# First norm of a hybrid decoder trunk: mean squares from a copy of x with tokens as rows

## What was changed

Every core gets the same tokens a second time as `x_rows`, with tokens as rows (4 MB), loaded in four pieces of two tiles (128 tokens each). ScalarE squares each tile of rows and accumulates along the row, which gives one sum per token on its partition. Logarithm and exponential then act on 128 x 8 numbers. VectorE multiplies the identity by each column of these roots (`spread`), TensorE multiplies a float32 matrix of ones by the eight results, within strip 2, and ScalarE copies what comes out into `rstd`. Gone are the squares of the feature tiles, GpSimd's seven additions, the split of the sum into two parts and the four matmuls behind the first pair of strips. GpSimd's first three loads (`kcext`, `cmask`, `eye`) no longer follow its additions.

```diff
@@ sync: order of loads
+            load(2)
+            for i in range(QT // 2):
+                if i == 3:
+                    load(3)
+                sp.dma_start(rows[:, 2 * i:2 * i + 2, :], x_rows[2 * i * P:(2 * i + 2) * P, :].rearrange(
+                    "(t p) d -> p t d", p=P)).then_inc(rows_in[i], 16)
...
-            for n in range(2, N):
+            for n in range(4, N):
                 load(n)
@@ gpsimd
-            for k in range(1, KT):
-
-                pool.wait_ge(squared, k + 1)
-                before = sq[:, 0, :] if k == 1 else acc[:]
-                nc.gpsimd.tensor_tensor(acc[:], before, sq[:, k % 4, :], ALU.add).then_inc(accumulated, 1)
-                pool.wait_ge(accumulated, k)
@@ scalar
-                if k >= 4:
-
-                    act.wait_ge(accumulated, max(k - 4, 1))
-                nc.scalar.activation(sq[:, k % 4, :], m.H[:, k, :], ACT.Square).then_inc(squared, 1)
+
+            def row_squares(tiles):
+                for t_ in tiles:
+                    if t_ % 2 == 0:
+                        act.wait_ge(rows_in[t_ // 2], 16)
+                    nc.scalar.activation(rows[:, t_, :], rows[:, t_, :], ACT.Square,
+                                         accum_out=means[:, 0, t_:t_ + 1]).then_inc(squared, 1)
 
             def root():
+                act.wait_ge(made, 4)
+                act.wait_ge(squared, QT)
+                nc.scalar.activation(means[:, 1, :], means[:, 0, :], ACT.Ln, bias=m.eps[:, 0:1],
+                                     scale=1.0 / D).then_inc(rooted, 1)
+                act.wait_ge(rooted, 1)
+                nc.scalar.activation(means[:, 2, :], means[:, 1, :], ACT.Exp, scale=-0.5).then_inc(rooted, 1)
+
+            def keep_root():
                 act.wait_ge(summed, 1)
-                nc.scalar.activation(lnv[:], strip_psum(m, 3), ACT.Ln, bias=m.eps[:, 0:1], scale=1.0 / D).then_inc(rooted, 1)
-                act.wait_ge(rooted, 1)
-                nc.scalar.activation(rstd[:], lnv[:], ACT.Exp, scale=-0.5).then_inc(rooted, 1)
+                nc.scalar.copy(rstd[:], strip_psum(m, 3)).then_inc(rooted, 1)
...
-            act.wait_ge(accumulated, KT - 1)
-            nc.scalar.copy(acc_hi[:], acc[:]).then_inc(acc_high, 1)
+            row_squares(range(6))
             split(2)
+            row_squares(range(6, QT))
             root()
+            keep_root()
             for n in range(2, N):
                 split(n + 1)
@@ vector
                 if n == 0:
-                    dve.wait_ge(rooted, 2)
+                    dve.wait_ge(rooted, 3)
...
-            dve.wait_ge(acc_high, 1)
-            nc.vector.tensor_tensor(acc_lo[:], acc[:], acc_hi[:].bitcast(F32), ALU.subtract).then_inc(acc_low, 1)
             split(2)
+            dve.wait_ge(made, 4)
+            dve.wait_ge(rooted, 2)
+            for t_ in range(QT):
+                nc.vector.tensor_scalar(spread[:, t_, :], m.ident[:], means[:, 2, t_:t_ + 1], None,
+                                        ALU.mult).then_inc(spread_out, 1)
@@ tensor
+            def spread_roots():
+                pe.wait_ge(spread_out, QT)
+                for t_ in range(QT):
+                    last = nc.tensor.matmul(strip_psum(m, 3)[:, t_ * P:(t_ + 1) * P], ones32[:], spread[:, t_, :],
+                                            start=(t_ % 4 == 0), stop=(t_ % 4 == 3))
+                last.then_inc(summed, 1)
...
-                        last = strip_products(nc, out, m.WHI[:, slot], m.WLO[:, slot], m.XH, m.XL, KT, columns(job))
+                        for k in range(KT):
+                            last = strip_tile_products(nc, out, m.WHI[:, slot], m.WLO[:, slot], m.XH, m.XL, k, KT,
+                                                       columns(job))
+                            if n == 2 and k == KT - 3:
+                                spread_roots()
...
-            pe.wait_ge(rounded, 1)
-            pe.wait_ge(acc_low, 1)
-            pe.wait_ge(made, 4)
-            for part in (acc_hi, acc_lo):
-                for cols in EVERY.parts:
-                    last = nc.tensor.matmul(strip_psum(m, 3)[:, cols], m.ones[:], part[:, cols], start=(part is acc_hi),
-                                            stop=(part is acc_lo))
-            last.then_inc(summed, 1)
@@ kernel: inputs of a core
-        arrays.append({"x": features_first(shifted), **places(core), **recent_tables(core), **shared})
+        arrays.append({"x": features_first(shifted), "x_rows": shifted, **places(core), **recent_tables(core), **shared})
```

More of the change, by code:

```diff
@@ L1763, with recent_front @@
 PSUM_SLOTS = 3
-def recent_front(nc, m, buf, tag, x, gains, place, nsa_in, nsa_gate, gate_b, cmp_strips, cmp_w2, cmp_pe, tables):
+def recent_front(nc, m, buf, tag, x, x_rows, gains, place, nsa_in, nsa_gate, gate_b, cmp_strips, cmp_w2, cmp_pe, tables):
     t = SEQ * 4
@@ L1777, in recent_front @@
     assert o <= big + 6 * t
-    lnv = m.at(f"flnv{tag}", big + 6 * t, [P, SEQ])
     gel = m.at(f"fgel{tag}", big + 6 * t, [P, 2, GROUPS * NCP])
@@ L1781, in recent_front @@
     rstd = m.at(f"frstd{tag}", big + 7 * t, [P, SEQ])
[L1782 to L1785, removed]
+    rows = m.at(f"frows{tag}", big + 12 * t, [P, QT, D])
+    spread = m.at(f"fspread{tag}", big + 10 * t, [P, QT, P])
+    means = m.at(f"fmeans{tag}", big + 9 * t, [P, 3, QT])
     GC = BRANCHES * HEADS
@@ L1789, in recent_front @@
     x_in = sems(nc, f"i{tag}", *[f"x{k}" for k in range(KT)])
-    (made, rounded, gains_in, squared, accumulated, acc_high, acc_low, summed, rooted, x_high, x_low, bias_in, gates_kept,
+    rows_in = sems(nc, f"i{tag}", *[f"rows{k}" for k in range(QT // 2)])
+    (made, rounded, gains_in, squared, spread_out, summed, rooted, x_high, x_low, bias_in, gates_kept,
      gates_turned, biased, gated, small_in, x2_high, x2_low, x2_fixed, gelled, kready, vready, kc_kept, kc_hi, kc_done,
      vc_high, vc_low, v_turned, v_high, v_low, q_high, q_low, table_in, rounded_in, unused) = sems(
-        nc, f"i{tag}", "made", "rounded", "gainsin", "squared", "accumulated", "acchigh", "acclow", "summed", "rooted",
+        nc, f"i{tag}", "made", "rounded", "gainsin", "squared", "spread", "summed", "rooted",
         "xhigh", "xlow", "biasin", "gateskept", "gatesturned", "biased", "gated", "smallin", "x2high", "x2low", "x2fixed",
@@ L1863, in _ @@
                     load(k)
+            load(2)
[4 more added lines that the diff above has]
+                    "(t p) d -> p t d", p=P)).then_inc(rows_in[i], 16)
             sp.dma_start(m.place[:], place).then_inc(bias_in, 16)
             sp.dma_start(m.gate_bias[:], gate_b.partition_broadcast(P)).then_inc(bias_in, 16)
-            for n in range(2, N):
+            for n in range(4, N):
                 load(n)
                 if n == 4:
-                    sp.wait_ge(rooted, 2)
+                    sp.wait_ge(rooted, 3)
                     sp.dma_start(pe_[:].rearrange("p w a r -> p w (a r)"), cmp_pe).then_inc(small_in, 16)
@@ L2142, in turn_gates @@
                 pe.wait_ge(st.drained, 2 + OUTPUTS.index(4) + 1)
-                pe.wait_ge(rooted, 2)
+                pe.wait_ge(rooted, 3)
                 for i in range(4):
@@ L4425, in features_first, with recent_layers @@
     return np.ascontiguousarray(a.T.reshape(KT, P, SEQ).transpose(1, 0, 2))
-def recent_layers(nc, m, tag, span, tables, cmp_strips, x, gains, place, pad_row, pad_blocks, nsa_in, nsa_gate, gate_b,
+def recent_layers(nc, m, tag, span, tables, cmp_strips, x_rows, x, gains, place, pad_row, pad_blocks, nsa_in, nsa_gate, gate_b,
                   cmp_w1, cmp_w2, cmp_pe, nsa_out, w1, w3, w2, sb_in, sb_queries, tail_w, final_gain, out, stored):
@@ L4433, in recent_layers @@
     b = RecentBuffers(m, tag)
-    recent_front(nc, m, b, tag, x, gains, place, nsa_in, nsa_gate, gate_b, cmp_strips, cmp_w2, cmp_pe, tables)
+    recent_front(nc, m, b, tag, x, x_rows, gains, place, nsa_in, nsa_gate, gate_b, cmp_strips, cmp_w2, cmp_pe, tables)
     recent_attention(nc, m, b, tag, tables, nsa_out, w_loaded)
@@ L4466, in release, with build_trunk @@
     nc.all_engine_barrier()
-def build_trunk(nc, out, tail_w, final_gain, tables, cmp_strips, **inputs):
+def build_trunk(nc, out, tail_w, final_gain, tables, cmp_strips, x_rows, **inputs):
     m = Memory(nc)
@@ L4473, in build_trunk @@
     stored, queries = nc.alloc_semaphore("recent_stored"), inputs.pop("sb_queries")
-    recent_layers(nc, m, "r", LATE, tables, cmp_strips, tail_w=tail_w, final_gain=final_gain, out=out, stored=stored,
+    recent_layers(nc, m, "r", LATE, tables, cmp_strips, x_rows, tail_w=tail_w, final_gain=final_gain, out=out, stored=stored,
                   sb_queries=queries, **inputs)
```

## What the kernel has to compute

```python
def _rmsnorm(x, g):
    xf = x.astype(jnp.float32)
    y = xf * lax.rsqrt(jnp.mean(xf * xf, axis=-1, keepdims=True) + RMS_EPS)
    return (y * g.astype(jnp.float32)).astype(x.dtype)

h = x                                             # 1024 tokens x 1024 features, float32
for i in range(DEPTH):                            # 2 layers
    a = _rmsnorm(h, mix_norm_g[i])                # i = 0: the norm that is changed
    mix = _nsa_mixer(a, ...)                      # begins with proj = a @ w_in (2608 columns)
    h = h + mix
    h = h + _swiglu(_rmsnorm(h, ffn_norm_g[i]), ffn_w1[i], ffn_w3[i], ffn_w2[i])
return _rmsnorm(h, final_norm_g)
```

## Baseline

| | before |
|---|---|
| time, median of 3 runs | 991.19 us (989.88 to 1015.51) |
| span of the profiled execution (its slowest core; it has no other time of its own) | 999.0 us |
| spans of its eight cores | 983.4 to 999.0 us |
| TensorE matmul busy | 905.4 us (91%) |
| VectorE busy | 670.2 us (67%) |
| ScalarE busy | 535.3 us (54%) |
| GpSimd busy | 204.9 us (21%) |

### One profiled run, no edit

The page is one execution under the profiler, slowest core; times in us unless marked ns, Lnnn a source line. Parts: engine busy times, 40 slices in busy tenths (PEclk is TensorE's granted clock), DMA queues, the critical chain, the costliest instruction groups (busy, mean ns, idle before and its releaser), DMA issues. The chain is left out here.

```text
span 999.0 us, 14868 instructions; the slowest of 8 cores (983.4 to 999.0 us)
## 1 busy us (share of the span) xinstructions
PE 905.4 (91%) x5586; PEld 822.9 (82%) x5586; DVE 670.2 (67%) x1034; ACT 535.3 (54%) x895; POOL 204.9 (21%) x230
## 2 busy tenths in 40 slices
PE   4999999985989889898879999999978899999996
PEld 3778788984978788798879999999966898778885
DVE  6663532456898979887655565565658688678675
ACT  7342521353788786886453333433456556467564
POOL 4400000016474765643330000000000111000000
PEclk9999999985999999999889999999998899878887
DMA  8212231240000000000335457654432566289980
GB/s 254 44 51 83 86 113 43 85 117 7 2 8 2 1 9 1 1 2 1 108 110 161 152 183 227 223 165 152 147 96 72 155 205 211 64 244 320 323 293 24
DMA packets 44143, 113.46 MB, mean 114 GB/s; under 512 B 5652, under 2 KB 6200, under 8 KB 44064
## 3 DMA queue, kind: packets, MB, share of 16 engines
q1 hardware_dynamic: 42992, 110.74, 35.9%
q0 software_dynamic: 1072, 1.69, 0.7%
HBM read 111.89 MB, written 0.52 MB: 113 GB/s over the span
## 5 line engine op out<-in xcount | busy, mean ns | idle before, releaser
L2896 ACT CAST WHI<-W 128x1024 fp32r<-128x1024 f32 (+1 forms) x76 | 78.0, 1027 | 142.5 <-PE PS L3043 80.7
L145 PE MATMUL PS<-XH,WHI 128*128 128x512 f32 (+3 forms) x392 | 126.5, 363 | 23.6 <-DVE WLO L332 15.4
L145 PE MATMUL PS<-XL,WHI 128*128 128x512 f32 (+3 forms) x392 | 123.4, 355 | 0.0
L145 PE MATMUL PS<-XH,WLO 128*128 128x512 f32 (+3 forms) x392 | 123.1, 354 | 0.0
L2967 DVE TENSOR_TENSOR WLO<-W,WHI 128x1024 fp32r<-128x1024 f32 (+1 forms) x76 | 91.6, 1206 | 43.8 <-ACT WHI L2896 43.2
L327 ACT CAST WHI<-W 128x1024 fp32r<-128x1024 f32 (+1 forms) x45 | 46.6, 1037 | 127.8 <-PE PS L145 112.9
L3043 PE MATMUL PS<-XH,WHI 128*128 128x304 f32 x352 | 107.5, 306 | 6.0 <-DVE WLO L2967 6.0
L3043 PE MATMUL PS<-XL,WHI 128*128 128x304 f32 x352 | 107.1, 304 | 0.0
L3043 PE MATMUL PS<-XH,WLO 128*128 128x304 f32 x352 | 106.9, 304 | 0.0
L145 PEld LDWEIGHTS PS<-XH,WHI 128*128 128x128 f32 (+1 forms) x392 | 74.7, 193 | 34.7 <-issue 12.2
L2402 ACT CAST rppr<-PS 128x384 fp32r<-128x384 f32 (+2 forms) x160 | 74.7, 485 | 36.5 <-PE PS L2758 34.5
(11 more groups left out here) (381 smaller groups left out, 2256.5 us busy)
## 6 DMA issues: line engine op xcount, KB each, us to landing
lstridedr<-tail_w SPq DMA_DIRECT2D x69, 512.0 KB, 7.4
W<-w SPq DMA_DIRECT2D x60, 512.0 KB, 4.0
W<-nsa_in SPq DMA_DIRECT2D x20, 512.0 KB, 4.0
W<-sb_in SPq DMA_DIRECT2D x16, 512.0 KB, 4.9
H<-x SPq DMA_DIRECT2D x8, 512.0 KB, 12.5
W<-cmp_strips SPq DMA_DIRECT2D x8, 512.0 KB, 4.3
W<-nsa_out SPq DMA_DIRECT2D x8, 512.0 KB, 4.0
lstridedr<-sb_queries SPq DMA_DIRECT2D x8, 512.0 KB, 5.5
```

The source lines that it names most:

```text
L145: last = nc.tensor.matmul(out[:, span.psum(part)], w[:, k, :], x[:, k, part], start=(k == 0 and w is whi and x is xh), stop=(k == n - 1 an ...
L2896: nc.scalar.copy(m.WHI[:, s % 2, 0:depth(s), :], m.W32[:, s % 2, 0:depth(s), :]).then_inc(high, 1)
```

## Forecast, written ahead of the run

The prediction took TensorE to bound the stage: strip 2 at about 38 us plus a 14.9 us chain starts strip 3 at about 52.6 instead of 51.9 us, 0.7 us later, so about 992 us, between 988 and 997.

## Timing with the edit

The kernel now needs 0.72% more time.

The kernel with the change took 997.66 us (996.09 to 1001.05) against 990.75 us before: the ratio is 1.0072, 95% interval 1.0058 to 1.0086, so about 7 us slower. One of the four runs before took 1015.51 us, with the cores of one die at a lower clock; such runs count in no ratio of this document.

What follows compares the result with a forecast made beforehand.

Steps and rivals of the forecast that it cites:

- TensorE bounds the stage: Stage of the change: TensorE works 28.00 of 28.00 us once strip 3 begins, so earlier shifts move all that follows.
- a chain of 14.9 us from strip 2's start to strip 3's: Six tiles 8.0 us, spreading matmuls 2.3, root copy 1.04, two drains 2.35, low part 1.22; strip 3 starts at about 52.6.
- The wait at its end: Before strip 3: TensorE waits some 2 us because the root arrives late.
- strip 2 starts at about 38 us in place of 40.68: Start of strip 2: faster low part, earlier cast and dropped matmuls, less a longer weight wait, bring it to about 38 us.
- the 1.5 us: Low part of strip 1's weights: without GpSimd's additions beside it, 2.71 us returns to 1.22, about 1.5 us gained.
- the 0.5 us for the squares gone from ScalarE's order: Strip 1's weights: ScalarE casts them without two squares ahead, about 0.5 us gained.
- the four matmuls that went: Before strip 2: the four matmuls that summed the squares go, some 1.2 us gained.
- the wait before strip 2: TensorE's wait for strip 2's weights grows from 0.19 us to nearly 1 us, because nothing fills it.
- TensorE warm perhaps 0.5 us sooner at the start: First strips: an earlier warm TensorE perhaps starts strip 2 a further 0.5 us earlier.
- the row loads land before they are needed: Row loads ahead of the squares: the extra 4 MB should have landed before they are needed.
- its strongest way to slower: Before strip 2: rows land late, ScalarE's squares hold back strip 2's cast, TensorE idles some 10 us, giving 1001 us.
- its way to faster: Start of the kernel: TensorE reaches its full rate several us earlier, giving up to 988 us.

## Looking back

### Why the prediction was wrong

**The main cause.** The kernel took 997.7 us where about 992 and at most 997 were forecast. The change makes the root of the mean square late. The weights of strip 3 (a strip is 128 columns of `w_in`) stood behind it in ScalarE's and VectorE's order, so TensorE waited 1.89 us for them and then ran at its low rate on half of the cores. Making these weights ahead of the root's copy and of the drains, and nothing else, took the ratio to the kernel before from 1.0072 (1.0058 to 1.0086) to 1.0035 (1.0017 to 1.0053): half of the loss. The forecast had this wait, and had strip 2 start so much earlier that it nearly paid for it; that gain is what did not come.

**Forecast: TensorE bounds the stage, and a shift of strip 3's start reaches the end.** Right. Strip 3 started 2.0 us earlier with its weights made first, and the time fell by 3.7 us. With the roots spread 2.7 us later the ratio was 1.0113 (1.0069 to 1.0157).

**Forecast: a chain of 14.9 us from strip 2's start to strip 3's (six tiles of strip 2, spreading, copy, drains, low part).** The sum was right: 14.86 us on core 5, with the links at 8.29 (tiles), 1.98 (spreading, to the start of the copy), 1.05, 2.27 and 1.27 us. It was right in part by luck, as the tiles took 0.3 us more than forecast and the spreading 0.3 less. The wait at its end, forecast at about 2 us, was 1.89.

**Forecast: strip 2 starts at about 38 us in place of 40.68.** This is the step that failed. It started at 39.7 to 40.8 us, on the median core at 40.2 against 40.8 before. The low part of strip 1's weights did fall from 2.71 to 1.23 us, but the 1.5 us, and the 0.5 us for the squares gone from ScalarE's order, were booked as if the weights were there. They were not: with the additions gone, GpSimd issued its three loads (0.4 MB) at 2 to 4 us, and on all eight cores strip 1's cast waited for its load until 13.5 to 14.3 us. Strip 1 started 0.7 us earlier than before (median) instead of 2. With these three loads moved back behind the squares, the cast came at 12.3 to 12.8 us, strip 1 started 2.0 us earlier than before, and strip 2 at 38.5 us. The forecast had no term for these loads. The Trainium skill says in DMA: Bandwidth & Descriptors, section "Issuing engines are not separate DMA queues", that loads of any engine run on the same 16 DMA engines and interleave. This trace agrees: the mask's load, one of the three, landed 10.7 us after its issue, against 3.0 when no load of x or of weights was beside it.

The two smaller terms of this step held: the four matmuls that went had stood between 39.42 and 40.68 us, and the wait before strip 2, forecast at nearly 1 us, was 1.10. But the step's own terms (1.5, 0.5 and 1.2 us less, 0.8 more) give 38.3 us, and with the chain 53.2 us for strip 3. The 52.6 us of the forecast are reached only with the further 0.5 us that it called possible.

The 2.71 us themselves, and their end, agree with what the Trainium skill says in the GPSIMD Engine Reference, section "Specifications": GpSimd shares its interfaces to SBUF with VectorE, and they contend when an instruction of VectorE has two inputs in SBUF. The low part has two, and it took 1.23 us both before GpSimd's first addition and after its last.

**Forecast: TensorE warm perhaps 0.5 us sooner at the start.** It did not come. The pairs of matmuls of strips 0 and 1 were issued every 0.85 us until 20.2 to 22.3 us, before the change until 20.3 to 21.7 (and on one core of before at the full rate, every 0.45 us, from 17.4 us). With GpSimd's loads moved back, four cores had the full rate by 15.9 to 17.5 us and started strip 2 at 37.2 to 38.0 us, the others at 39.1 to 39.6. So the rate at the start is worth over 1 us on a core, and it varies from execution to execution.

**Not forecast: the low rate behind the wait for strip 3's weights.** Behind these 1.89 us the pairs came every 0.85 us in place of 0.45 for up to 4 us on four cores. Those cores took 12.8 us from strip 3's start to its drain, the others 11.2: 1.6 us. From 55.7 to 59.0 us the granted clock of core 5 was 0.53, which is the lower of TensorE's two levels, 1.2 in place of 2.4 GHz, for nearly all of that time. Which cores have it differs from run to run. With throwaway matmuls in the wait no core had it, but the kernel was not measured faster (1.0111, 1.0051 to 1.0171), so its share in the time is read from the trace and not shown by a run.

**Forecast: the row loads land before they are needed.** Nearly right for the profiled execution: six cores waited 1.09 or 1.10 us before strip 2, the two whose cast stood behind the row squares 1.42 and 1.53. It was right in sum too, as with a quarter of the rows the ratio was 1.0071. But the margin is small. In other executions TensorE waited 2.7 to 5.3 us before strip 2 on seven cores, all of them cores on which it had run at the full rate from strip 1's start. There it was done with strip 1 some 2 us early and met the rows. Behind that wait it fell to the low rate, so nothing was left of the gain. What the prediction gave as its strongest way to slower thus exists, at half the size, on single cores, and it takes away the earlier full rate that the prediction gave as its way to faster.

**Not forecast: a wait of 0.34 to 1.34 us near 141 us on all cores.** It stayed in every variant, on all cores or all but one. Its cause is open.

**The sum.** Strip 3 started at 55.1 us (median) against 51.8 before, so 3.3 us; on a core with the low rate, 1.6 more; and 1.1 for the wait near 141 us. That is 6.0 us, and on the slowest core VectorE's first drain of a query strip moved by 5.9 (190.2 to 196.0). The last 1 us or so of the 7.1 arises after that; the runs don't tell it from the differences in granted clock (0.958 to 0.963 after, 0.964 to 0.967 on cores 0 to 3 before). The forecast of 992 us had 0.7 us for the first term and nothing for the other two. Its first term is off by 2.6 us, and nearly all of that is strip 2's start.

### What to carry to other kernels

A result made later by a cheaper way is paid for by whatever stands behind it in each engine's order: list, for every engine that handles it, what that engine does next and who waits for that, and put work that doesn't need the result ahead of it. When an engine loses work, look at what it issues next. Transfers that its old work held back will start at once, here beside the first loads of x and of weights.

Before booking a gain from a faster step, check when its input lands. Here VectorE's step became 1.5 us shorter, but the cast ahead of it began 0.8 us later on the median core, because its load landed later.

### What the runs showed of the hardware

A pause of TensorE of 1.9 us before strip 3 was followed by up to 4 us at half the issue rate (0.85 us for a pair of 512-column matmuls in place of 0.45) on four cores of eight, with a granted clock of 0.53 on core 5, and by the full rate on the others. With GpSimd's loads moved back it was seven cores of eight, with a quarter of the rows three, and behind a pause of 4.62 us all eight. Before strip 2, pauses of 1.1 to 1.9 us were followed by the full rate, and eight pauses of 1.96 to 5.27 us by the low one (granted clock 0.50 behind one of 3.26 us). The Trainium skill's TensorE: Matmul & The Clock Gate, section "What's actually happening", names two rates, 1.2 and 2.4 GHz, and the pairs at 0.85 and 0.45 us agree with half and full.

Eight float32 matmuls of 128 columns are 16 entries in the trace. Each entry lasts 0.275 us, close to the 0.283 us that the forecast took for one matmul from the page's transposes, but they overlap: from the first one's start to the next strip matmul passed 1.70 us, 0.21 for each of the eight. A mean duration times a count is too much for a series of them.

The load behind the wait near 141 us took 5.7 us on core 2, against 3.6 for the same load before. A 16 KB fetch of instructions lies on the DMA engines between 138.0 and 138.5 us on this core, within that load; before, it lay between 135.0 and 135.5, within the next load, which TensorE does not wait for. The changed program has 32 instructions more, so such a fetch can meet another load. That it is the cause was not tried; the coincidence is all that the traces show.
